# Six half-size slots in place of three for the merge weights of an encoder block

### What does this kernel compute?

```python
# per batch element: y_A, y_B from attention outputs [4096, 512] @ [512, 1024]
y_a = mla_attention(...) @ w_branch_a
y_b = chunk_attention(...) @ w_branch_b
merged = sigmoid(gate_a) * y_a + sigmoid(gate_b) * y_b
x = x + g2[:, None, :] * (merged @ w_out)          # w_out [1024, 1024]
h = modulate(rmsnorm(x, ffn2_norm), sh3, sc3)
x = x + 0.5 * g3[:, None, :] * swiglu(h, ffn2_w_in, ffn2_w_out)
```

### What was edited?

The three `side` slots of 4 KB per partition become six of 2 KB. A unit is now one branch for two row blocks, or the output product for one, so there are 16 units per tile in the place of 8, each loaded when the unit six before it has been used. The first six loads are issued at the start of the merge with one gate-row load between the fourth and the fifth.

```diff
--- before.py
+++ after.py
@@ -143,7 +143,7 @@
         st3 = contextlib.ExitStack()
         sb = mem(st3)
         sq3, scaled3, rs3 = sb("sq3", 4096, BF16), sb("scaled3", 1024, F32), sb("rs3", 1024, F32)
-        side, sg3 = [sb("side%d" % i, 2048, BF16) for i in range(3)], sb("sg3", 1024, F32)
+        side, sg3 = [sb("side%d" % i, 1024, BF16) for i in range(6)], sb("sg3", 1024, F32)
         X3b = [sb("X3b%d" % k, 1024, F32) for k in range(5)]
         oin, mg, hT3, X3a = sb("oin", 4096, BF16), sb("mg", 4096, BF16), sb("hT3", 8192, BF16), sb("X3a", 8192, F32)
         zin, act3 = sb("zin", 2048, F32), sb("act3", 22528, BF16)
@@ -180,7 +180,7 @@
             sig("h2_in%d" % i, 16) for i in range(2)]
         T_in, oB_out, oA_out, z_out = [sig("T_in%d" % i, 16) for i in range(2)], [sig("oB_out%d" % i, 16) for i in range(2)], [
             sig("oA_out%d" % i, 16) for i in range(2)], [sig("z_out%d" % i, 16) for i in range(3)]
-        side_in, o_in, z_in, x1_in = [sig("side_in%d" % i, 16) for i in range(3)], sig("o_in", 16), [
+        side_in, o_in, z_in, x1_in = [sig("side_in%d" % i, 16) for i in range(6)], sig("o_in", 16), [
             sig("z_in%d" % i, 16) for i in range(4)], [sig("x1_in%d" % k, 16) for k in range(8)]
         out_out = [sig("out_out%d" % k, 16) for k in range(8)]
 
@@ -398,12 +398,12 @@
         merge_jobs = [(w, tl, m) for tl in range(2) for w in ("B", "O") for m in range(8)]
 
         def side_unit(p, tl, q):
-            return (p * 2 + tl) * 8 + q
+            return (p * 2 + tl) * 16 + q
 
         def side_last(v):
 
-            p, tl, q = v // 16, v // 8 % 2, v % 8
-            return (p, "B", tl, 4 * (q // 2) + 3) if q < 4 else (p, "O", tl, 2 * (q - 4) + 1)
+            p, tl, q = v // 32, v // 16 % 2, v % 16
+            return (p, "B", tl, 2 * (q // 2) + 1) if q < 8 else (p, "O", tl, q - 8)
 
         def step_at(f, p, s):
 
@@ -730,8 +730,8 @@
 
             def side_unit_in(p, tl, q):
                 v = side_unit(p, tl, q)
-                e.wait_ge(*side_in[v % 3].at(v))
-                return side[v % 3]
+                e.wait_ge(*side_in[v % 6].at(v))
+                return side[v % 6]
 
             def merge_mm(p, w, tl, m, k):
                 key = (p, w, tl, m)
@@ -740,9 +740,9 @@
                     if (m, k) == (0, 0):
                         e.wait_ge(*o_in.at((p, tl)))
                     if i == 0:
-                        acc[key] = side_unit_in(p, tl, 2 * (m // 4) + ab), two(mgp, (p, tl, m, ab))
+                        acc[key] = side_unit_in(p, tl, 2 * (m // 2) + ab), two(mgp, (p, tl, m, ab))
                     R, b = acc[key]
-                    b0 = ((m % 4) * 4 + i) * 128
+                    b0 = ((m % 2) * 4 + i) * 128
                     mm = e.matmul(b, lhsT=R[:, b0:b0 + 128], rhs=oin[:, ab * 2048 + i * 512:ab * 2048 + (i + 1) * 512],
                                   start=i == 0, stop=i == 3)
                     if i == 3:
@@ -751,10 +751,9 @@
                     if (m, k) == (0, 0):
                         e.wait_ge(*mg_row.at((p, tl, 7)))
                     if k == 0:
-                        acc[key] = side_unit_in(p, tl, 4 + m // 2), two(x_mix, (p, tl, m))
+                        acc[key] = side_unit_in(p, tl, 8 + m), two(x_mix, (p, tl, m))
                     R, b = acc[key]
-                    b0 = ((m % 2) * 8 + k) * 128
-                    mm = e.matmul(b, lhsT=R[:, b0:b0 + 128], rhs=half(mg, k), start=k == 0, stop=k == 7)
+                    mm = e.matmul(b, lhsT=R[:, k * 128:(k + 1) * 128], rhs=half(mg, k), start=k == 0, stop=k == 7)
                     if k == 7:
                         mm.then_inc(*o_sum.done((p, tl, m)))
 
@@ -1719,12 +1718,15 @@
                                 ).then_inc(*o_in.done((p, tl) if ab else (p, tl, 0)))
 
             def side_load(v):
-                if v >= 3:
-                    p, w, tl, m = side_last(v - 3)
-                    e.wait_ge(*(br_sum.at((p, tl, m, (v - 3) % 2)) if w == "B" else o_sum.at((p, tl, m))))
-                q = v % 8
-                e.dma_start(out=side[v % 3][:, :],
-                            in_=wbf[U_SIDE + q // 2][:, (q % 2) * 2048:(q % 2 + 1) * 2048]).then_inc(*side_in[v % 3].done(v))
+                if v >= 6:
+                    p, w, tl, m = side_last(v - 6)
+                    e.wait_ge(*(br_sum.at((p, tl, m, v % 2)) if w == "B" else o_sum.at((p, tl, m))))
+                q = v % 16
+                if q < 8:
+                    u, c0 = U_SIDE + q // 4, (q % 2) * 2048 + (q // 2 % 2) * 1024
+                else:
+                    u, c0 = U_SIDE + 2 + (q - 8) // 4, q % 4 * 1024
+                e.dma_start(out=side[v % 6][:, :], in_=wbf[u][:, c0:c0 + 1024]).then_inc(*side_in[v % 6].done(v))
 
             def x1_row(p, k):
                 if p >= 2:
@@ -1733,9 +1735,9 @@
                             in_=x1T[k * 128:(k + 1) * 128, p * 1024:(p + 1) * 1024]).then_inc(*x1_in[k].done(p))
 
             def after_job(p, w, tl, m):
-                for v in range(p * 16 + tl * 8, p * 16 + tl * 8 + 8):
-                    if side_last(v) == (p, w, tl, m) and v + 3 < 64:
-                        side_load(v + 3)
+                for v in range(side_unit(p, tl, 0), side_unit(p, tl, 16)):
+                    if side_last(v) == (p, w, tl, m) and v + 6 < 128:
+                        side_load(v + 6)
                 if w == "B":
                     z = (p * 2 + tl) * 8 + m
                     if z + 4 < 16:
@@ -1755,10 +1757,11 @@
                     for s in range(3):
                         e.wait_ge(*z_out[s].at(15 - (15 - s) % 3))
                     e.wait_ge(*w_copy[0].at(15))
-                    side_load(0)
-                    side_load(1)
+                    for v in range(4):
+                        side_load(v)
                     z_load(0)
-                    side_load(2)
+                    for v in range(4, 6):
+                        side_load(v)
                     for a in range(1, 4):
                         z_load(a)
                 if n == n0 + 17:
```

### Where does the old version spend its time?

One profiled execution on the slowest core, in us unless ns is written; L12 is line 12 of the kernel. 1 busy time (PEld: TensorE's weight loads), 2 busy tenths in 40 slices (PEclk: granted clock), 3 DMA queues, 4 the chain that ended last, 5 costly groups with the idle time before them and its releaser, 6 DMA issues.

```text
span 3292.1 us, 54577 instructions; the slowest of 8 cores (3258.2 to 3292.1 us)
## 1 busy us (share of the span) xinstructions
PE 3108.2 (94%) x19474; PEld 1504.0 (46%) x19474; DVE 1346.1 (41%) x2329; ACT 1422.0 (43%) x1877; POOL 160.0 (5%) x313
## 2 busy tenths in 40 slices
PE   3999999999999888889999998899999999999997
PEld 1444444444444444445555554444444444444443
DVE  4223535424415566632333444533335324433312
ACT  3112423444214656678787775642233224123311
POOL 0000100100002000001111000000001000000101
PEclk9889999999999999999999999999999999999999
DMA  9869666544642101178998526426426633732322
GB/s 254 190 141 214 220 198 191 170 132 134 155 127 74 41 27 40 44 124 140 149 153 149 116 92 215 142 69 207 158 90 178 203 117 111 225 120 87 124 69 87
DMA packets 157236, 450.59 MB, mean 137 GB/s; under 512 B 16048, under 2 KB 48816, under 8 KB 143280
## 3 DMA queue, kind: packets, MB, share of 16 engines
q1 hardware_dynamic: 126752, 354.52, 35.4%
q0 software_dynamic: 30224, 92.59, 15.8%
HBM read 395.44 MB, written 126.35 MB: 158 GB/s over the span
## 4 chain that ended last, share of the span: by engine, by line
PE 84%; DMA 5%; ACT 4%; DVE 3%; issue 3%; SPq 0%; ACTq 0%; DVEq 0%; POOL 0%; POOLq 0%
PE pp L526 36%; PE pp L543 18%; PE pp L703 6%; PE pp L791 6%; PE pp L583 4%; PE pp L757 3%; PE pp L726 3%; PE pp L746 2%; DMA adaw<-wada 1%; PE pp L624 1%; ACT pbM L1059 1%; DMA side<-wbf 1%; DMA zin<-zT 1%; ACT qx L1002 1%; PE pp L780 1%
## 5 line engine op out<-in xcount | busy, mean ns | idle before, releaser
L526 PE MATMUL pp<-hT,ringb 128*128 128x512 bf16 x2816 | 626.1, 380 | 1.2 <-DVE oNm L1397 1.2
L526 PE MATMUL pp<-hT,ring 128*128 128x512 bf16 x2752 | 622.7, 391 | 0.0
L1059 ACT ACTIVATE pbM<-pp 128x1024 bf16<-128x1024 f32 x512 | 517.9, 1024 | 163.9 <-PE pp L703 134.7
L1156 DVE TENSOR_TENSOR act<-sg,pp 128x512 bf16<-128x512 f32 x352 | 241.6, 687 | 808.9 <-PE pp L526 632.8
L905 ACT ACTIVATE sg<-pp 128x512 f32<-128x512 f32 x352 | 208.4, 593 | 779.5 <-PE pp L526 776.4
L526 PEld LDWEIGHTS pp<-hT,ring 128*128 128x128 bf16 x2752 | 275.6, 100 | 345.5 <-issue 89.4
L526 PEld LDWEIGHTS pp<-hT,ringb 128*128 128x128 bf16 x2816 | 275.9, 98 | 334.3 <-issue 3.7
L543 PE MATMUL pp<-act,ringb 128*128 128x512 bf16 x1408 | 308.0, 379 | 0.0
L543 PE MATMUL pp<-act,ring 128*128 128x512 bf16 x1408 | 307.8, 379 | 0.0
L791 PE MATMUL pp<-h,wbig 128*128 128x512 bf16 x1024 | 294.0, 379 | 3.2 <-DVE zs L1373 2.1
L726 PEld LDWEIGHTS pp<-VE,pbM 128*128 128x128 bf16 x4224 | 203.5, 97 | 122.2 <-issue 3.6
(11 more groups left out here) (156 smaller groups left out, 2683.1 us busy)
## 6 DMA issues: line engine op xcount, KB each, us to landing
ringb<-wbf SPq DMA_DIRECT2D x44, 1024.0 KB, 6.0
adaw<-wada SPq DMA_DIRECT2D x72, 512.0 KB, 6.5
ring<-wbf SPq DMA_DIRECT2D x33, 1024.0 KB, 7.2
zT<-zs SPq DMA_DIRECT2D x128, 256.0 KB, 4.6
side<-wbf SPq DMA_DIRECT2D x64, 512.0 KB, 5.6
zin<-zT SPq DMA_DIRECT2D x64, 512.0 KB, 6.3
wbf<-wsrc POOLq DMA_DIRECT2D x92, 256.0 KB, 7.7
ringb<-wbf SPq DMA_DIRECT2D x32, 704.0 KB, 4.1
```

The lines of the kernel that those rows point to most:

```text
L526: mm = e.matmul(bank(b + hf), lhsT=R[:, b0:b0 + 128], rhs=hrow(f, k, tl), start=k == 0, stop=k == 7)
L1059: e.activation(out=dst, in_=src[:, :], func=AF.Exp, scale=SCALE_MLA).then_inc(*s_exp.done(n))
L1156: e.tensor_tensor(out=actrow(f, j, tl), in0=half(sgt, s % 2), in1=bank(pair_at(f, p, s) + 1), op=ALU.mult).then_inc(*act_row.done((f, p, s)))
```

### How long did it take before?

| what | before |
|---|---|
| median of 3 runs | 3521.79 us (3281.06, 3648.64, 3521.79) |
| profiled execution, its own time | 3293.58 us |
| its span on the slowest core | 3292.1 us |
| spans of the 8 cores | 3258.2 to 3292.1 us |
| granted TensorE clock, by core | 0.983 to 0.993 |
| TensorE matmuls busy | 3108.2 us, 94% |
| VectorE busy | 1346.1 us, 41% |
| ScalarE busy | 1422.0 us, 43% |
| DMA traffic | 450.59 MB, mean 137 GB/s |

### What was predicted before the run?

TensorE was taken to bound the stretch with the merge; 16.4 us of slot waits removed and about 4 us given back made 12 us less, from about 3287 to 3275 us, range 3257 to 3295 us.

### Faster or slower?

The edit hardly moved the run time (-0.26%).

| what | before | after |
|---|---|---|
| median time, 20 runs each, same chip | 3283.15 us | 3277.26 us |
| ratio after/before, 95% interval | | 0.9974 [0.9962, 0.9986] |
| profiled execution, its own time | 3293.58 us | 3275.19 us |
| its span on the slowest core | 3292.1 us (core 7) | 3273.7 us (core 3) |
| DMA packets, bytes | 157236, 450.59 MB | 166453, 450.60 MB |

The ratio is taken from the undisturbed runs of both kernels; the three times shown ahead of the prediction hold two disturbed ones, which is why their median is so much higher. The change makes the kernel 0.26% faster, 8.5 us of 3283 (4.6 to 12.5 us by the interval).

The account below looks back on a forecast made before the run.

Parts of the forecast that it names:

- What bounds the merge: Stretch with the merge: TensorE bounds; largest single entry is branch matmuls waiting for a weight slot, 16.4 us in 5 waits.
- One detail of the reading: Second branch's second unit: with six slots, loaded after row block 1, needed at row block 6, over 20 us later.
- The size of the loads: Merge weight loads: a half-size load should land no later than the full one's median of 5.6 us; bytes unchanged.
- What comes back: Branch matmuls: with PE earlier, their 4.0 us wait for VectorE to free a bank may grow by some 4 us.
- The first term: Branch matmuls' waits for weight slots: all five go, 16.4 us removed.
- The second: Branch matmuls' wait for VectorE to free a bank: about 4 us given back.
- the landing of the gate rows: Gate-row loads: still 6.3 us to land, a reason why only some of the removed time is won.
- The way to the other side: SyncE's in-order queue: 64 more issues of 0.332 us delay gate rows and FFN weights; 3308 us, 0.6% slower if all surfaced.
- The number: Whole kernel: 3275 us, 12 us or 0.4% less than a base of about 3287 us.

### Why was the prediction right, and where a term was off?

**What bounds the merge, right.** The prediction said that TensorE's largest wait in this stretch was for weight slots, because the second branch's second unit went into the slot that row block 3 freed and was needed in row block 4. The trace before shows it: load issued at 2812.81, first branch of row block 4 done at 2817.24, and the second branch 4.4 us later, when its weights were there. This is also the main cause of the measured outcome, a ratio of 0.9974 [0.9962, 0.9986]: all waits for slots went, 14.4 us a core in the mean of 8 cores to 0.0. It was tested from both sides. With the six half-size slots kept and only the second branch's late units issued at the old moment, 13.0 us of the waits came back and the stretch from the first weight load to the end took 1324.0 us, as before (1322.5; changed 1314.0). That kernel's time, at 0.9991 [0.9963, 1.0019], does not decide by itself. With half-size loads in three slots, where the short lead occurs three times a tile, the kernel took 1.007 [1.0047, 1.0093] of the time before, with 30.0 us of slot waits. One detail of the reading was loose: only the half of that unit for row blocks 6 and 7 is loaded after row block 1; by the code the half for row blocks 4 and 5 is loaded even earlier, after the last output product of the tile before.

**The size of the loads, rightly left out of the gain.** The prediction let a half-size load land "no later". It landed in 4.8 us against 5.7, in the mean of 8 cores' medians; the two cores shown by the profiles, with 5.1 and 5.6, differ by less. Size alone does not win the time: in three slots the half-size loads landed in 4.4 us, and the slot waits doubled. The Trainium skill, page "DMA: Bandwidth & Descriptors", section "Anatomy of one DMA — SWDGE (gpsimd) path", gives a transfer as about 2.0 us fixed plus its bytes at 436 GB/s, for loads issued by GpSimd; by that, an estimate, 256 KB less saves 0.6 us. These loads are SyncE's, and on the two cores shown their shortest landings differ by just that, 3.5 and 2.9 us. The medians over 8 cores differ by more, 0.9 us, and with the late units put back the same half-size loads took 5.4 us, so the medians hold the traffic of the moment too.

**What comes back, partly the right mechanism, and a term left out.** The sum was 16.4 us removed and about 4 given back, 12 us in all; measured were 8.5 us (4.6 to 12.5). The first term was read on the slowest core and is 14.4 us in the mean. The second was to be the wait of the branch matmuls for VectorE to free a bank, grown because TensorE arrives earlier. That wait grew by 2.7 us, all of it in the last FFN, and it fell back when the late units were put back (3.2 us, before 3.6), as the mechanism wants. But the waits for VectorE grew by 9.1 us in all: also by 4.2 us at the first output product and by 2.2 us at the gate projection ahead of the merge, of which 1.8 us less waiting for the attention outputs makes good a part. With the slot waits put back, 4.7 of the 9.1 us were still there, 2.8 at the first output product and 1.9 at the gate projection. So about half of what was given back is not uncovered by the won time but comes with the new loads, for which the sum had no term.

In the last FFN, where 4.8 of the 9.1 us lie, the prediction had the landing of the gate rows as a reason but not their round: two slots, each busy for its landing plus about 4.5 us, against 10.4 us for two row blocks. With an eighth of the gate-row bytes the waits for VectorE there fell from 6.5 to 0.0 us (before the change: 1.7) and the ratio to 0.9955 [0.9933, 0.9976].

**The way to the other side, half right.** The prediction feared 64 more issues in SyncE's in-order program ahead of the gate rows, 21 us if all of it surfaced. Nothing near that surfaced, and with the gate-row load put ahead of the refills the ratio was 0.997 [0.9946, 0.9994]. But the weight loads do cost the gate rows time, and by that run it is not through their order in the queue. With the six slots loaded once and never again, the gate rows landed in 4.9 us in the place of 6.0 (mean of 8 cores' medians), the waits for VectorE in the last FFN went from 6.5 to 0.2 us, and the ratio was 0.9934 [0.9912, 0.9956]. The same bytes cost less before the change: the waits for VectorE in the last FFN were 1.7 us, and the gate rows landed in 5.7 us. The half-size loads are issued at more moments of the branch products; that this spread is the reason was not tried.

**The number, helped by luck.** 3277.26 us against 3275 is closer than the terms were. The base was taken as about 3287 us, and the median of 20 runs is 3283.15; the gain was put at 12 us, and 8.5 were measured. The two errors, each of about 4 us, cancel in part.

**What stays open.** The 2.2 us more at the gate projection come where the first burst of weight loads is issued. With three such first loads of 256 KB that wait was 3.2 us a core, with four 2.4, with five 6.0 and with six 5.7 to 8.7 us over four kernels; but before, with three loads of 512 KB, the same bytes as six, it was 4.1. Whether the number of first loads or chance sets it was not tried by itself.

### What carries over to other kernels?

Judge a round of buffers by lead, the work between the release of a slot and the first use of its next content, at the worst place of the round, and compare it with a landing under load (here 7.9 and 8.6 us in the chain, against a median of 5.6); for the same bytes, smaller units raise the worst lead, and four slots of 2 KB did as well as six. Check each size also by its worst place: three slots of 2 KB were slower than three of 4 KB. Before counting a removed wait in full, look for the next round on the same path: its period (landing plus the work that holds the slot) against the pace of the consumer says how much comes back; and count what the new loads themselves do to the other streams, which was about half of it here. Where two streams share the DMA engines, fewer bytes in one shorten the round of the other, and a change of their order need not.

### What did the runs show of the hardware?

Halving a weight load from 512 to 256 KB took 0.6 us off the shortest landing (3.5 to 2.9 us) and 0.9 us off the mean of 8 cores' median landings (5.7 to 4.8). A 512 KB gate-row load landed in 4.9 us with the weight loads away and in 6.0 us beside them, again the mean of 8 medians. One execution's first 600 us ran at a granted clock of 0.95 on two of its cores; on one of them the first FFN's matmuls took 391 ns in the mean against 379, and that alone was 27 us, three times the effect of the change: a page of one core can't show an effect of this size, the stretch that the change touches, over all cores, can.
